# Feed-forward's first tokens prepared inside the mixer's last tiles: a two-layer diffusion backbone on one core

## Chip, core and metric

The kernel runs on 1 core of one Trainium2 chip. The metric is device time in microseconds (us) of one execution. Engines: TensorE (PE; its weight loads are PEld), VectorE (DVE), ScalarE (ACT), GpSimd (POOL), SyncE (SP). DMAs are issued by SP and POOL here, each into its own queue.

## What is computed

The part that matters of the reference, with 1024 tokens of width 1024:

```python
if even:
    hx = _modulate(x, mx[0], mx[1])
    hc = _modulate(ctx, mc[0], mc[1])
    yx, yc = _attn_gmlp_mixer(hx, hc, cos, sin, w_in[i], attn_sink[i], gm_gain[i],
                              gm_w_s[i], gm_b_s[i], w_out[i], advance_ctx)
    x = x + mx[2] * yx
    x = x + mx[5] * _swiglu(_modulate(x, mx[3], mx[4]), ffn_w_gate[i], ffn_w_up[i], ffn_w_down[i])
else:
    x = x + mx[2] * _multiscale_pool(_modulate(x, mx[0], mx[1]), pool_w[i], pool_scale[i])
    x = x + mx[5] * _moe_swiglu(...)
```

`_modulate` is an RMS norm with a shift and a scale; the mixer ends with a product by `w_out` (1024 x 1024), `_swiglu` is `(silu(h @ w_gate) * (h @ w_up)) @ w_down` with 2816 hidden features. After both layers comes a last norm.

## The kernel before

The program is a row of phases: modulation, input projection, attention, mixer output, dense feed-forward, pooling, routing, experts, output. Each phase is a block in which the five engines run their own instruction streams, tied by semaphores. At its end all engines drain and meet in a barrier, the phase's semaphores are cleared, and they meet again (`phase_semaphores`, L102).

Products are made of fp32 numbers split in two: a rounded part and the rest (`hi`, `lo`), with three products (hi hi, hi lo, lo hi) for one. ScalarE rounds, VectorE subtracts.

`mixer_output_phase` (from L864) first makes the remaining modulation vectors, turns the gating weights, rounds and splits `w_out` and makes 8 gating products with `v_gm`. Then it walks 8 tiles of 128 tokens. For tile t TensorE turns tile t+1 (`turn`, 4 transposes) and projects tile t (`project`: 2 halves of 512 columns with 24 products of 128x128 by 128x512 each, L1032 to L1034). VectorE (`add`) multiplies by the gate and adds the tile of x; ScalarE (`norm`) takes squares, the root, and after VectorE's reciprocal writes the normed rows. ScalarE's order is: copies of tile t+1 (`round_cat`), then the norm of tile t. Normed rows of tiles 0 to 3 stay in SBUF (`x_first`), those of tiles 4 to 7 are stored to `xn` in DRAM. POOL stores the new x of every tile (`x2`, L971) and `xn` (L973), and at the end waits for the last landings (L975). SP loads tile t of x into one of two buffers once the stores of tile t-2 landed.

`expert_mlp_phase` (from L1766) is used for the dense feed-forward and for the experts. The feed-forward has 2 passes of 512 tokens and 11 chunks of 256 hidden features. Ahead of the first pass `turn_rows` turns 4 tiles in 8 steps of one 128-wide stripe each (L2089), `ready_tokens` on ScalarE applies scale and shift (L2306) and rounds (L2309), `split_tokens` on VectorE takes the rest (L2475). After them in ScalarE's stream come `round_g` and `round_u` of chunk 0 (L2262), in VectorE's `rest_g` and `rest_u` (L2413). TensorE's `hidden` waits for the split tokens and the split weights of chunk 0, then makes 96 products of 512 columns for a chunk. SP asks for the weights of chunk 0 and 1 and for `w_down` of chunk 0 as soon as the phase begins (L1961, L1963, L1969). POOL loads the second pass's tokens once the first are turned, and tables for the pooling phase (L2047).

Of the kernel before, what the change touches and what calls it, by code (L numbers as in the profile page):

```python
# [37 lines left out]
VEC_ROWS = 2 * len(REST_VECTORS)  # L38

# [824 lines left out]
def mixer_output_phase(nc, b_ada, gm, dram, keep):  # L864
# [4 lines left out]
    with ctx:  # L869
# [20 lines left out]
        first = sb("first", [VEC_ROWS, 2, P])  # L890
        vec_bias = sb("vec_bias", [VEC_ROWS, 512])
        vec = sb("vec", [VEC_ROWS, 512])
        w_s = sb("w_s", [P, GM_GROUPS, P])
        w_s_t = sb("w_s_t", [P, GM_GROUPS, P])
        bias = sb("bias", [P, GM_GROUPS])
        gain = sb("gain", [P, GM])
        eps = sb("eps", [P, 1])
        v_sum, root, rstd = sb("v_sum", [P, TX]), sb("root", [P, TX]), sb("rstd", [P, TX])
        cat_hi = [sb(f"cat_hi{i}", [P, KD, P], R) for i in range(2)]
        cat_lo = [sb(f"cat_lo{i}", [P, KD, P], R) for i in range(2)]  # L900
        gated = sb("gated", [P, D])
        x_new = [sb(f"x_new{i}", [P, D]) for i in range(2)]

        x_norm = [keep["x_first"][:, t, :] for t in range(TILES_PASS)] + [sb(f"x_norm{i}", [P, D])[:, :] for i in range(2)] * 2
        ssum, sroot, srstd = (sb(n, [P, TX]) for n in ("ssum", "sroot", "srstd"))
# [14 lines left out]
        x_st = [sem(f"x_st{i}") for i in range(2)]  # L920
# [8 lines left out]

        block = ctx.enter_context(nc.Block())  # L930
# [3 lines left out]
        def _(sp):  # L934
# [27 lines left out]
        def _(pool):  # L962
# [6 lines left out]
            for t in range(TX):  # L969
                pool.wait_ge(x_normed, t + 1)  # L970
                pool.dma_start(dram["x2"][t * P:(t + 1) * P, :], x_new[t % 2][:, :]).then_inc(x_st[t % 2], 16)  # L971
                if t >= TILES_PASS:
                    pool.dma_start(dram["xn"][t * P:(t + 1) * P, :], x_norm[t]).then_inc(x_st[t % 2], 16)  # L973
            for i in range(2):
                pool.wait_ge(x_st[i], stores(TX - 2 + i))  # L975

        @block.tensor
        def _(pe):
# [41 lines left out]

            def project(t):
# [6 lines left out]
                for half in range(2):  # L1028
                    bank = y_ps[2 * (t % 2) + half]
# [14 lines left out]
        def _(act):  # L1044
# [8 lines left out]
            round_w(0)  # L1053
            for i in range(2):
# [15 lines left out]
            def norm(t):  # L1070
                act.wait_ge(x_ok, t + 1)
                if t < TILES_PASS:
                    act.wait_ge(vec_mm, 1)
                elif t >= TILES_PASS + 2:
# [7 lines left out]

            round_cat(0)
            for t in range(TX):
                if t + 1 < TX:
                    round_cat(t + 1)
                norm(t)

        @block.vector
        def _(dve):  # L1090
# [69 lines left out]
            for half in range(2):  # L1160
                dve.wait_ge(gate_mm, half + 1)
                dve.tensor_copy(keep["gate0"][:, half * 512:(half + 1) * 512], gate_ps[half][:, :]).then_inc(gate_ok, 1)
            for t in range(TX):
                if t + 1 < TX:
                    rest_cat(t + 1)
                add(t)
# [599 lines left out]
def expert_mlp_phase(nc, name, shape, weights, columns, ident, rows_of, y_rows, table, aside=None, gate_row=None, results=None, y_out=None, last_stored=None, x_rows=None):  # L1766
# [19 lines left out]
    with ctx:  # L1786
# [12 lines left out]

        gu_hi = [sb(f"gu_hi{i}", [P, KD, 2, CHUNK_FF], R) for i in range(2)]  # L1800
        gu_lo, raw_gu = zip(*(in_place(f"gu_lo{i}", [P, KD, 2, CHUNK_FF]) for i in range(2)))
# [3 lines left out]
        d_hi = [sb(f"d_hi{i}", [P, FB, D], R) for i in range(2)]  # L1805
        d_lo, raw_d = zip(*(in_place(f"d_lo{i}", [P, FB, D]) for i in range(2)))
        if x_rows is None:
            x_rows = sb("x_rows", [P, TILES_PASS, D])

        x = sb("x", [P, KD, 2, TOKENS], R)  # L1810

# [29 lines left out]


# [108 lines left out]
        def _(sp):  # L1951
# [37 lines left out]
            load_in(0, 0, 0, expert_of(0))  # L1989
# [3 lines left out]
        def _(pool):  # L1993
# [65 lines left out]
            if table is None:  # L2059
                each_pass(pool, one_pass)  # L2060
# [12 lines left out]
        def _(pe):  # L2073
# [175 lines left out]
            for k in range(KD):  # L2249
                turn_rows(0, k)  # L2250
# [3 lines left out]
        def _(act):  # L2254
# [124 lines left out]
            if table is None:  # L2379
                ready_tokens(0)  # L2380
# [13 lines left out]
        def _(dve):  # L2394
# [124 lines left out]
            def one_pass(p, width, narrow):  # L2519
# [7 lines left out]
                def step(c, par, share=2, rest_next=True):  # L2527
# [64 lines left out]
            for k in range(KD):  # L2592
                split_tokens(0, k)
            if table is None:
# [6 lines left out]
def backbone(nc, a, tables, out):  # L2601
# [6 lines left out]
    with outer:  # L2608
# [23 lines left out]

        right, right_short, left, tokens_side = ExitStack(), ExitStack(), ExitStack(), ExitStack()
        with left:
            keep["attn_cols"] = left.enter_context(nc.sbuf_tensor("attn_cols", [P, 4, KD], F))
            keep["c_silu"] = left.enter_context(nc.sbuf_tensor("c_silu", [P, 2, KD], F))
            with right:
                with tokens_side:
# [12 lines left out]
                    for name, shape in (("pick", [P, 2 * VEC_ROWS - 1]), ("vec_part", [VEC_ROWS, 512]), ("u", [P, TX, D // 2]), ("v_gm", [P, TX, D // 2]), ("v_sums", [P, TX, 2])):  # L2651
# [118 lines left out]
```

## Time and profile before

| what | us |
|---|---|
| median of 3 runs | 3946.48 (3943.25 to 3946.82) |
| the profiled execution | 3940.43 |
| its span, first to last instruction | 3938.4 |
| TensorE matmul busy in the span | 3622.0 (92%) |
| VectorE busy | 2275.8 (58%) |
| ScalarE busy | 1662.4 (42%) |

The views used below: windows give busy times of each engine in a stretch of the span, with the granted TensorE clock (1.00 is the higher of its two levels, 0.50 the lower). A timeline row gives the start, the time from the first start to the last end of the instructions merged in it, engine, line, operation, tiles and count, and in brackets the idle time of the engine before it and what ended that. A row of a line's view gives for one engine and operation the count, shortest, median and longest duration in ns, and first and last start.

### The profile page before, as it was taken

The page shows a single profiled execution, that of the slowest core. Times are in us where ns is not written, and L with a number is a line of the kernel's source. Part 1 is how long each engine was busy: PE and PEld are TensorE (multiplying, and loading weights), DVE is VectorE, ACT ScalarE, POOL GpSimd, SP SyncE. Part 2 cuts the span into 40 slices and gives each one's busy share as a digit, 9 for nine tenths or more (in the row PEclk, how much of TensorE's full clock was granted, in tenths as well). Part 3 has the DMA queues.
Part 4 walks back from the last instruction along what each step waited for, and adds up shares of the span by engine and source line. Part 5 has one row for each costly group of instructions (what it writes and reads, how often), then busy time and mean ns, then how long its engine had stood idle before and what let it go on. Part 6 is the DMA issues. An engine that isn't in the chain of part 4 may idle for free. (4 is left out here: it accounts for less than half of the span.)

```text
span 3938.4 us, 61110 instructions
## 1 busy us (share of the span) xinstructions
PE 3622.0 (92%) x22550; PEld 3318.8 (84%) x22551; DVE 2275.8 (58%) x2997; ACT 1662.4 (42%) x1943; POOL 296.5 (8%) x247
## 2 busy tenths in 40 slices
PE   7989897999999865999999999989999899999995
PEld 4986576888888653989999999988899898998995
DVE  3557634444444364866655555558565697665665
ACT  4225524222322153754443343347443465444444
POOL 0006401000000001010010010000100100000001
PEclk8999998999999987999999999999999999999997
DMA  6513325332322134974454354459543665545553
GB/s 220 214 56 113 121 75 202 98 98 96 107 96 96 46 147 147 357 236 173 160 174 140 137 162 138 143 165 367 184 156 131 182 245 183 181 160 150 199 174 137
DMA packets 408821, 627.11 MB, mean 159 GB/s; under 512 B 18227, under 2 KB 332211, under 8 KB 408616
## 3 DMA queue, kind: packets, MB, share of 16 engines
q1 hardware_dynamic: 384136, 534.68, 39.1%
q0 software_dynamic: 24192, 88.98, 7.7%
q8 instruction: 88, 1.44, 0.2%
q14 instruction: 117, 0.96, 0.1%
q10 hardware_dynamic: 288, 1.05, 0.1%
HBM read 579.46 MB, written 46.15 MB: 159 GB/s over the span
## 5 line engine op out<-in xcount | busy, mean ns | idle before, releaser
L2413 DVE TENSOR_TENSOR moe_gu_lo<-moe_raw_gu_lo,moe_gu_hi 128x2048 fp32r<-128x2048 f32 x254 | 580.7, 2286 | 160.9 <-ACT moe_gu_hi L2262 160.5
L2262 ACT ACTIVATE moe_gu_hi<-moe_raw_gu_lo 128x2048 fp32r<-128x2048 f32 x254 | 485.9, 1914 | 276.6 <-DMA moe_raw_gu_lo<-in_moe_w_gate 224.2
L2102 PE MATMUL moe_g<-moe_x,moe_gu_hi 128*128 128x336 f32 (+4 forms) x1344 | 416.9, 310 | 29.0 <-issue 20.3
L2469 DVE SCALAR_TENSOR_TENSOR moe_y_t<-moe_y,moe_cols,moe_y_t 128x288 f32<-128x288 f32 (+4 forms) x728 | 372.6, 536 | 105.7 <-PE moe_y L2104 105.1
L2104 PE MATMUL moe_g<-moe_x,moe_gu_lo 128*128 128x336 f32 (+4 forms) x1344 | 415.3, 309 | 0.0
L2103 PE MATMUL moe_g<-moe_x,moe_gu_hi 128*128 128x336 f32 (+4 forms) x1344 | 415.2, 309 | 0.0
L2102 PE MATMUL moe_y<-moe_h,moe_d_hi 128*128 128x336 f32 (+4 forms) x1344 | 412.5, 307 | 2.8 <-DVE moe_y_t L2465 2.8
L2102 PE MATMUL moe_u<-moe_x,moe_gu_hi 128*128 128x336 f32 (+4 forms) x1344 | 410.2, 305 | 0.0
L2104 PE MATMUL moe_u<-moe_x,moe_gu_lo 128*128 128x336 f32 (+4 forms) x1344 | 410.0, 305 | 0.0
L2104 PE MATMUL moe_y<-moe_h,moe_d_lo 128*128 128x336 f32 (+4 forms) x1344 | 409.9, 305 | 0.0
L2103 PE MATMUL moe_u<-moe_x,moe_gu_hi 128*128 128x336 f32 (+4 forms) x1344 | 409.6, 305 | 0.0
L2103 PE MATMUL moe_y<-moe_h,moe_d_hi 128*128 128x336 f32 (+4 forms) x1344 | 409.5, 305 | 0.0
L2449 DVE TENSOR_TENSOR moe_h_full<-moe_h_full,moe_u 128x336 f32<-128x336 f32 (+4 forms) x168 | 80.4, 479 | 483.8 <-PE moe_u L2104 483.8
L2413 DVE TENSOR_TENSOR moe_d_lo<-moe_raw_d_lo,moe_d_hi 128x2048 fp32r<-128x2048 f32 x126 | 287.7, 2284 | 10.8 <-ACT moe_d_hi L2262 10.8
L2102 PEld LDWEIGHTS moe_g<-moe_x,moe_gu_hi 128*128 128x128 f32 x1344 | 259.1, 193 | 31.1 <-issue 31.1
L2294 ACT ACTIVATE moe_h<-moe_h_full 128x336 fp32r<-128x336 f32 (+5 forms) x196 | 87.0, 444 | 456.9 <-DVE moe_h_full L2449 456.9
L2103 PEld LDWEIGHTS moe_g<-moe_x,moe_gu_hi 128*128 128x128 f32 x1344 | 258.4, 192 | 0.0
L2104 PEld LDWEIGHTS moe_g<-moe_x,moe_gu_lo 128*128 128x128 f32 x1344 | 258.4, 192 | 0.0
L2102 PEld LDWEIGHTS moe_y<-moe_h,moe_d_hi 128*128 128x128 f32 x1344 | 253.7, 189 | 3.5 <-DVE moe_y_t L2465 3.5
L2102 PEld LDWEIGHTS moe_u<-moe_x,moe_gu_hi 128*128 128x128 f32 x1344 | 254.0, 189 | 0.0
L2104 PEld LDWEIGHTS moe_u<-moe_x,moe_gu_lo 128*128 128x128 f32 x1344 | 253.3, 188 | 0.0
L2103 PEld LDWEIGHTS moe_u<-moe_x,moe_gu_hi 128*128 128x128 f32 x1344 | 253.2, 188 | 0.0
(388 smaller groups left out, 8169.3 us busy)
## 6 DMA issues: line engine op xcount, KB each, us to landing
moe_raw_gu_lo<-in_moe_w_gate SPq DMA_DIRECT2D x127, 1024.0 KB, 4.9
moe_raw_gu_lo<-in_moe_w_up SPq DMA_DIRECT2D x127, 1024.0 KB, 7.1
moe_raw_d_lo<-in_moe_w_down SPq DMA_DIRECT2D x126, 1024.0 KB, 5.0
ffn_raw_gu_lo<-in_ffn_w_gate SPq DMA_DIRECT2D x22, 1024.0 KB, 5.4
ffn_raw_gu_lo<-in_ffn_w_up SPq DMA_DIRECT2D x22, 1024.0 KB, 7.9
ffn_raw_d_lo<-in_ffn_w_down SPq DMA_DIRECT2D x22, 1024.0 KB, 4.9
proj_w_mod<-in_w_ada POOLq DMA_DIRECT2D x10, 2048.0 KB, 9.9
att_w_mod<-in_w_ada SPq DMA_DIRECT2D x10, 2048.0 KB, 7.8
```

The lines of the kernel that those rows point to most:

```text
L2102: pe.matmul(bank[:, 0:width], wh, moving[:, 0, 0:width], start=start, stop=False)
L2103: pe.matmul(bank[:, 0:width], wh, moving[:, 1, 0:width], start=False, stop=False)
L2104: return pe.matmul(bank[:, 0:width], wl, moving[:, 0, 0:width], start=False, stop=stop)
L2262: act.activation(hi[par][:, :, :], raw[par][:, :, :], ACT.Copy).then_inc(rounded, 1)
L2294: act.activation(h[par][:, f, 0, 0:width], h_full[:, f, 0:width], ACT.Copy).then_inc(h_rounded, 1)
L2413: dve.tensor_tensor(lo[par][:, :, :], raw[par][:, :, :], hi[par][:, :, :].bitcast(F), ALU.subtract).then_inc(split, 1)
L2449: dve.tensor_tensor(h_full[:, f, 0:width], h_full[:, f, 0:width], up, ALU.mult)\
L2469: dve.scalar_tensor_tensor(y_t[:, db, 0:cols], y_ps[db % 4][:, 0:cols], gate, y_t[:, db, 0:cols], ALU.mult, ALU.add).then_inc(y_added, 1)
```

## The change

The first 512 tokens are turned, modulated, rounded and split inside the mixer's tiles 4, 5 and 6: step 0 ahead of the second half of tile 4's products, step 1 ahead of the first and 2 and 3 ahead of the second half of tile 5's, 4 and 5 and then 6 and 7 in the same way in tile 6. The turned stripes go to the two PSUM banks of the gating products, the split tokens to the place in SBUF where the feed-forward reads them. SP loads the feed-forward's first `w_gate` and `w_up` chunk in the mixer, behind x tiles 0 and 1. The rows are stored from SP, and the mixer doesn't wait for the last landings: POOL's and VectorE's streams of the feed-forward do, before the first use of that memory. At the head of the feed-forward the counts of turned, rounded and split tokens are raised without work. Buffers move: `x_new` and the late `x_norm` into the memory of `v_gm` (so SP's first x load waits for the gating products), `gated` over `w_s`, `w_s_t` over `mod_sum` (so its copy waits for the vector sums), small ones to the other end of SBUF; in the shared feed-forward function `x` and the first `gu_lo` stand behind the `w_down` buffers.

```diff
@@ mixer_output_phase @@
+        TOKENS_AT = {4: ((), (0,)), 5: ((1,), (2, 3)), 6: ((4, 5), (6, 7))}
+        x_st = keep["x_st"]
+        tok_ps = [b.rearrange("p t h -> p (t h)") for b in gm_ps]
...
+            def store(t):
+                sp.wait_ge(x_normed, t + 1)
+                sp.dma_start(dram["x2"][t * P:(t + 1) * P, :], x_new[t % 2][:, :]).then_inc(x_st[t % 2], 16)
+                if t >= TILES_PASS:
+                    sp.dma_start(dram["xn"][t * P:(t + 1) * P, :], x_norm[t]).then_inc(x_st[t % 2], 16)
+
+            sp.wait_ge(mixed, GM_GROUPS)
             for t in range(TX):
                 if t >= 2:
+                    store(t - 2)
 
                     sp.wait_ge(x_st[t % 2], stores(t - 2))
-                    sp.wait_ge(x_normed, t - 1)
                 sp.dma_start(x_new[t % 2][:, :], x_tiles[t]).then_inc(x_ld[t % 2], 16)
                 if t == 1:
+                    for side, w in enumerate(ffn_w):
+                        sp.dma_start(keep["ffn_first_raw"][:, :, side, :],
+                                     w[0, 0:D, 0:CHUNK_FF].rearrange("(k p) f -> p k f", p=P)).then_inc(keep["ffn_first_ld"], 16)
                     sp.wait_ge(vec_ok, 1)
...
+            for t in range(TX - 2, TX):
+                store(t)
             sp.wait_ge(mod_st, 32)
...
-            for t in range(TX):
-                pool.wait_ge(x_normed, t + 1)
-                pool.dma_start(dram["x2"][t * P:(t + 1) * P, :], x_new[t % 2][:, :]).then_inc(x_st[t % 2], 16)
-                if t >= TILES_PASS:
-                    pool.dma_start(dram["xn"][t * P:(t + 1) * P, :], x_norm[t]).then_inc(x_st[t % 2], 16)
-            for i in range(2):
-                pool.wait_ge(x_st[i], stores(TX - 2 + i))
...
+            def turn_tokens(k):
+
+                if k == 0:
+                    pe.wait_ge(x_normed, TILES_PASS)
+                if k >= 2:
+                    pe.wait_ge(tok_whole, k - 1)
+                for t in range(TILES_PASS):
+                    x = pe.transpose(tok_ps[k % 2][:, t * P:(t + 1) * P], keep["x_first"][:, t, k * P:(k + 1) * P],
+                                     keep["ident"][:, :])
+                x.then_inc(tok_turned, 1)
...
                 for half in range(2):
+                    if t in TOKENS_AT:
+                        for k in TOKENS_AT[t][half]:
+                            turn_tokens(k)
...
+            act.wait_ge(vec_mm, 1)
...
+            def ready_tokens(k):
+
+                if k == 0:
+                    act.wait_ge(gate_ok, 1)
+                act.wait_ge(tok_turned, k + 1)
+                act.activation(ffn_x_raw[:, k, 1, :], tok_ps[k % 2][:, :], ACT.Identity, scale=ffn_cols[:, 0, k:k + 1],
+                               bias=ffn_cols[:, 1, k:k + 1]).then_inc(tok_whole, 1)
+                act.wait_ge(tok_whole, k + 1)
+                act.activation(ffn_x[:, k, 0, :], ffn_x_raw[:, k, 1, :], ACT.Copy).then_inc(tok_rounded, 1)
+
             round_cat(0)
             for t in range(TX):
                 if t + 1 < TX:
                     round_cat(t + 1)
+                for ks in TOKENS_AT.get(t, ()):
+                    for k in ks:
+                        ready_tokens(k)
                 norm(t)
...
             for t in range(TX):
                 if t + 1 < TX:
                     rest_cat(t + 1)
+                for ks in TOKENS_AT.get(t, ()):
+                    for k in ks:
+                        split_tokens(k)
                 add(t)
                 norm(t)
@@ expert_mlp_phase @@
-            load_in(0, 0, 0, expert_of(0))
+            if early is None:
+                load_in(0, 0, 0, expert_of(0))
+            else:
+
+                sp.wait_ge(early["ffn_first_ld"], 32)
+                sp.sem_inc(g_loaded[0], 16)
+                sp.sem_inc(u_loaded[0], 16)
             each_pass(sp, one_pass)
...
             if table is None:
+                for stored in early["x_st"]:
+                    pool.wait_ge(stored, X_STORED)
                 each_pass(pool, one_pass)
...
-            for k in range(KD):
-                turn_rows(0, k)
+            if early is None:
+                for k in range(KD):
+                    turn_rows(0, k)
+            else:
+                pe.sem_inc(x_turned, KD)
             each_width(pe, "pe", one_pass)
...
             if table is None:
-                ready_tokens(0)
+                act.sem_inc(x_whole, KD)
+                act.sem_inc(x_rounded, KD)
             round_g(0, 0, 0)
             round_u(0, 0, 0)
...
                         dve.wait_ge(y_turned, p * KD + T0)
+                        if early is not None and p == 0:
+                            for stored in early["x_st"]:
+                                dve.wait_ge(stored, X_STORED)
...
-            for k in range(KD):
-                split_tokens(0, k)
-            if table is None:
+            if table is not None:
+                for k in range(KD):
+                    split_tokens(0, k)
+            else:
+                dve.sem_inc(x_split, KD)
                 rest_g(0, 0, 0)
                 rest_u(0, 0, 0)
```

## Rows read from the trace of the kernel before

**Rows 1.** Windows: length; PE, PEld, DVE, ACT, POOL busy; granted clock; DMA share; GB/s

```profile
440.00:460.00 20.00, 18.68 (x107) 12.40 (x106) 15.35 (x38) 10.80 (x30) 11.15 (x8) 1.00 0.01 1
506.00:600.30 94.30, 93.98 (x408) 75.49 (x408) 27.83 (x44) 24.21 (x40) 5.39 (x10) 0.98 0.24 90
600.30:629.10 28.80, 5.64 (x32) 4.95 (x32) 10.49 (x14) 17.22 (x23) 8.59 (x12) 0.66 0.66 227
629.10:700.00 70.90, 70.83 (x304) 58.51 (x305) 32.23 (x27) 25.52 (x22) 0.84 (x1) 0.97 0.52 179
```

**Rows 2.** Timeline of TensorE across the phase boundary: start, length, line, operation

```profile
599.82 0.40 PE L1034 MATMUL mix_y_ps<-mix_w_hi,mix_cat_lo 128*128 128x512 f32 x1
...
629.17 0.77 PE L2102 MATMUL ffn_g<-ffn_x,ffn_gu_hi 128*128 128x512 f32 x1 [9.49 <-issue]
...
633.14 0.39 PE L2102 MATMUL ffn_g<-ffn_x,ffn_gu_hi 128*128 128x512 f32 x1
```

**Rows 3.** Timeline of ScalarE across the phase boundary

```profile
604.02 0.29 ACT L1079 ACTIVATE mix_sroot<-mix_ssum,mix_eps 128x1 f32<-128x1 f32 x1
604.54 1.15 ACT L1081 ACTIVATE mix_x_norm<-mix_x_new,mix_srstd 128x1024 f32<-128x1024 f32 x1 [0.23 <-DVE mix_srstd L1138]
614.20 0.78 ACT L2306 ACTIVATE ffn_h_full<-ffn_g,ffn_cols 128x512 f32<-128x512 f32 x1 [8.51 <-PE ffn_g L2089]
...
624.85 3.69 ACT L2262 ACTIVATE ffn_gu_hi<-ffn_raw_gu_lo 128x2048 fp32r<-128x2048 f32 x2
```

**Rows 4.** Timeline of POOL and SP across the phase boundary

```profile
605.98 0.53 POOL L971 DMA_DIRECT2D scratch_x<-mix_x_new  x1 [10.14 <-ACT mix_x_norm L1081]
...
612.54 0.38 SPq L1961 DMA_DIRECT2D ffn_raw_gu_lo<-in_ffn_w_gate  x1
```

**Rows 5.** Views by line: POOL's wait and drains, SP's drain, its load

```profile
L975 POOLq EVENT_SEMAPHORE  x1: 17/17/17, 610.3 to 610.3; - x1
L869 POOLq DRAIN  x1: 1038/1038/1038, 610.5 to 610.5; - x1
L1786 POOLq DRAIN  x1: 12557/12557/12557, 1363.1 to 1363.1; - x1
L122 SPq DRAIN  x1: 123/123/123, 30.3 to 30.3; - x1
28.94 1.29 SPq L2648 DMA_DIRECT2D w_first_raw<-in_w_in  x1
```

**Rows 6.** Views by tile: issue and landing of x_new, then landing of xn

```profile
L953 SPq DMA_DIRECT2D mix_x_new<-in_x x8: 328/342/1438, 477.4 to 587.5; - x8
DMA to landing us min/median/max: 2.9/3.2/11.5
...
DMA to landing us min/median/max: 3.8/7.5/19.2
```

**Rows 7.** Timeline at the boundary from attention to mixer

```profile
469.69 0.42 DVE L786 COPY att<-att_out_ps 128x256 f32<-128x256 f32 x1 [1.42 <-PE att_out_ps L740]
470.84 0.37 SPq L935 DMA_DIRECT2D mix_w_s<-in_gm_w_s  x1
```

**Rows 8.** Timelines of VectorE, TensorE and ScalarE in the mixer's tiles

```profile
554.15 1.29 DVE L1129 TENSOR_TENSOR mix_gated<-mix_y_ps,gate 128x512 f32<-128x512 f32 x2 [4.35 <-PE mix_y_ps L1034]
565.79 1.29 DVE L1129 TENSOR_TENSOR mix_gated<-mix_y_ps,gate 128x512 f32<-128x512 f32 x2 [4.34 <-PE mix_y_ps L1034]
553.96 0.60 PE L1018 MATMUL mix_turn_ps<-ident,u 128*128 128x128 f32 x4
591.66 0.40 PE L1032 MATMUL mix_y_ps<-mix_w_hi,mix_cat_hi 128*128 128x512 f32 x1
592.36 0.40 PE L1032 MATMUL mix_y_ps<-mix_w_hi,mix_cat_hi 128*128 128x512 f32 x1
558.45 1.15 ACT L1081 ACTIVATE x_first<-mix_x_new,mix_srstd 128x1024 f32<-128x1024 f32 x1 [0.23 <-DVE mix_srstd L1138]
571.66 0.58 ACT L1067 ACTIVATE mix_cat_hi<-mix_turn_ps 128x512 fp32r<-128x512 f32 x1
```

More of the change, by code:

```diff
@@ L38 @@
 VEC_ROWS = 2 * len(REST_VECTORS)
+FFN_X_FROM = 80 * 1024
 KD = D // P
@@ L888, in mixer_output_phase @@
         w_lo = sb("w_lo", [P, KD, D], R)
-        first = sb("first", [VEC_ROWS, 2, P])
+        first = ctx.enter_context(nc.sbuf_tensor("mix_first", [VEC_ROWS, 2, P], F, side="right"))
         vec_bias = sb("vec_bias", [VEC_ROWS, 512])
         vec = sb("vec", [VEC_ROWS, 512])
+        gated = nc.alloc_sbuf_tensor_at("mix_gated", [P, D], F, offset=nc.sbuf_base)
         w_s = sb("w_s", [P, GM_GROUPS, P])
-        w_s_t = sb("w_s_t", [P, GM_GROUPS, P])
-        bias = sb("bias", [P, GM_GROUPS])
+        w_s_t = nc.alloc_sbuf_tensor_at("mix_w_s_t", [P, GM_GROUPS, P], F, offset=keep["x_first_at"] + TILES_PASS * D * 4)
         gain = sb("gain", [P, GM])
-        eps = sb("eps", [P, 1])
-        v_sum, root, rstd = sb("v_sum", [P, TX]), sb("root", [P, TX]), sb("rstd", [P, TX])
+        bias, eps, v_sum, root, rstd, ssum, sroot, srstd = (
+            ctx.enter_context(nc.sbuf_tensor(f"mix_{n}", [P, w], F, side="right"))
+            for n, w in (("bias", GM_GROUPS), ("eps", 1), ("v_sum", TX), ("root", TX), ("rstd", TX), ("ssum", TX),
+                         ("sroot", TX), ("srstd", TX)))
         cat_hi = [sb(f"cat_hi{i}", [P, KD, P], R) for i in range(2)]
         cat_lo = [sb(f"cat_lo{i}", [P, KD, P], R) for i in range(2)]
[L901 to L905, printed above, removed]
+        x_new, x_late = ([nc.alloc_sbuf_tensor_at(f"mix_{n}{i}", [P, D], F, offset=keep["v_gm_at"] + (2 * j + i) * D * 4)
+                          for i in range(2)] for j, n in enumerate(("x_new", "x_norm")))
+        x_norm = [keep["x_first"][:, t, :] for t in range(TILES_PASS)] + [x_late[i][:, :] for i in range(2)] * 2
+        TOKENS_AT = {4: ((), (0,)), 5: ((1,), (2, 3)), 6: ((4, 5), (6, 7))}
+        ffn_x, ffn_x_raw, ffn_cols = keep["ffn_x"], keep["ffn_x_raw"], keep["ffn_cols"]
         gm_ps = [ps(f"gm{i}", [P, TX, HEAD]) for i in range(2)]
@@ L919, in mixer_output_phase @@
                              "s_rstd", "x_normed"))
-        x_st = [sem(f"x_st{i}") for i in range(2)]
+        x_st = keep["x_st"]
+        tok_turned, tok_whole, tok_rounded, tok_split = (sem(n) for n in ("tok_turned", "tok_whole", "tok_rounded", "tok_split"))
+        tok_ps = [b.rearrange("p t h -> p (t h)") for b in gm_ps]
         def stores(t):
@@ L928, in by_feature @@
             return keep["att"][:, :, t * P:(t + 1) * P] if half == 0 else turn_ps[t % 2][:, :, :]
+        assert nc.sbuf_base <= keep["ffn_x_at"] and keep["ffn_x_at"] + KD * 2 * (TOKENS + CHUNK_FF) * 4 <= nc.sbuf_top
         block = ctx.enter_context(nc.Block())
@@ L1763, in _, with expert_mlp_phase @@
                 dve.scalar_tensor_tensor(x[t], x[t], rstd[:, t:t + 1], gain[:, :], ALU.mult, ALU.mult).then_inc(done, 1)
-def expert_mlp_phase(nc, name, shape, weights, columns, ident, rows_of, y_rows, table, aside=None, gate_row=None, results=None, y_out=None, last_stored=None, x_rows=None):
+def expert_mlp_phase(nc, name, shape, weights, columns, ident, rows_of, y_rows, table, aside=None, gate_row=None, results=None, y_out=None, last_stored=None, x_rows=None, early=None):
     F, R = mybir.dt.float32, mybir.dt.float32r
@@ L1798, in expert_mlp_phase @@
         sem = phase_semaphores(nc, ctx, name)
+        if x_rows is None:
+            x_rows = sb("x_rows", [P, TILES_PASS, D])
         gu_hi = [sb(f"gu_hi{i}", [P, KD, 2, CHUNK_FF], R) for i in range(2)]
-        gu_lo, raw_gu = zip(*(in_place(f"gu_lo{i}", [P, KD, 2, CHUNK_FF]) for i in range(2)))
+        second = in_place("gu_lo1", [P, KD, 2, CHUNK_FF])
+        d_hi = [sb(f"d_hi{i}", [P, FB, D], R) for i in range(2)]
+        d_lo, raw_d = zip(*(in_place(f"d_lo{i}", [P, FB, D]) for i in range(2)))
+        if early is not None:
+            assert nc.sbuf_base == early["ffn_x_at"], (nc.sbuf_base, early["ffn_x_at"])
+        x = sb("x", [P, KD, 2, TOKENS], R)
+        gu_lo, raw_gu = zip(in_place("gu_lo0", [P, KD, 2, CHUNK_FF]), second)
+        if early is not None:
+            x, raw_gu = early["ffn_x"], (early["ffn_first_raw"], raw_gu[1])
         g_hi, u_hi = ([w[:, :, side, :] for w in gu_hi] for side in range(2))
@@ L1804, in expert_mlp_phase @@
         raw_g, raw_u = ([w[:, :, side, :] for w in raw_gu] for side in range(2))
[L1805 to L1810, printed above, removed]
         h_full = sb("h_full", [P, FB, TOKENS])
@@ L1840, in expert_mlp_phase @@
         y_done, y_added, y_turned, y_left, y_right = (sem(n) for n in ("y_mm", "y_add", "y_t2", "y_l", "y_r"))
+        X_STORED = 16 * (TX - TILES_PASS + TILES_PASS // 2) if early is not None else 0
         gate_loaded = sem("gate_ld") if table is not None else None
@@ L2630, in backbone @@
         named = outer.enter_context(nc.semaphore("named"))
+        keep["x_st"] = [outer.enter_context(nc.semaphore(f"x_st{i}")) for i in range(2)]
+        keep["ffn_first_ld"] = outer.enter_context(nc.semaphore("ffn_first_ld"))
         right, right_short, left, tokens_side = ExitStack(), ExitStack(), ExitStack(), ExitStack()
```

25 lines of the change are left out of this document (18 added, 7 removed).

## Prediction

> **What bounds the kernel now.** I read the stages first [rows 1]. While the mixer's output projection runs (506 to 600.3 us) TensorE is busy 93.98 of 94.30 us, and from 629.1 us on 70.83 of 70.90. Between them lie 28.8 us with 5.64 us of TensorE work. Whatever shortens that hole moves all that follows, because the feed-forward behind it stands on TensorE alone. The change works on this hole and on the tiles just before it.
>
> TensorE's timeline [rows 2] gives the edges: the last product of the mixer starts at 599.82, the first product of the feed-forward at 629.17. The other engines' timelines say what the hole is made of. The last product ends at 599.82 + 0.40 = 600.22; VectorE's add and the norm follow, and ScalarE's last norm copy runs 604.54 to 605.69 [rows 3]. POOL stores the last rows from 605.98, waits for their landing until 610.3, drains for 1.04 us more, and the next phase begins at 612.54 [rows 4, 5]. Then ScalarE makes rounded tokens of turned ones, 8 steps from 614.20, and comes to the first weights only at 624.85, though they were asked for at 612.54 [rows 3, 4]. From there it is 4.32 us (round, split, first product) to 629.17. So three pieces: 5.5 us of add and norm, 6.85 us from the norm's end to the next phase (605.69 to 612.54), 12.3 us from there to the weights' rounding. Then 4.32 us that stay.
>
> **The change, part by part.**
>
> *Boundary.* Stores now come from SP, nobody waits in the mixer for the last landing, and POOL has nothing to drain. New path from the norm's end: a wait on SP (about 0.2 us, my estimate from POOL's 0.29 between 605.69 and 605.98 [rows 3, 4]), two store issues at 0.34 us [rows 6] plus small gaps, 0.8 us; SP's drain 0.12 [rows 5]; the barrier. The barrier is read where nothing else was pending, between attention and mixer: last copy ends 470.11, next phase starts 470.84 [rows 7], 0.73 us. Sum 1.85 us where 6.85 stood: 5.0 us gained. Bounds: SP's drain followed a load that was just issued (28.94 plus 1.29, drain at 30.3, 0.12 us [rows 5]), never a store. If a store holds it, up to the landing (610.3 minus 606.0, about 4.3 us) comes back; if POOL's share of the barrier shrinks too, 0.3 us more is gained. I take the SP row, being the same engine and queue.
>
> *Tokens and first weights gone from the feed-forward's head.* At its start only a few semaphore counts are left, so ScalarE can round the first weights about 0.2 us after the phase begins, where it took 12.3 us (612.54 to 624.85). 12.1 us gained. The weights lie there since some 90 us: SP asks for them behind x tiles 0 and 1, once the gating products are through, which come before the first projection at 506 us.
>
> *Turns in the mixer's tiles.* One step turns 4 x 128x128. Its price in a full stream: a tile takes 565.79 - 554.15 = 11.64 us, 48 products take 16 x 0.70 = 11.20 [rows 8], so the one turn in it costs 0.44. Eight steps: 3.5 us, wholly on the path, as TensorE has no gap there. Upper bound: all at the lower clock, twice that, 7 us; the mixer's clock is 0.98 in the mean [rows 1], so 3.5.
>
> *ScalarE's part of it.* 8 x 1.33 us (614.20 to 624.85 [rows 3]) of Identity and Copy, 10.7 us in tiles 4 to 6, where it is busy 24.21 of 94.3 us in all [rows 1]. That work is hidden, but its order makes waits: the bank of step k is free only when step k-2 was read. Count from the end of a tile's products on TensorE, 0.19 before VectorE's add (553.96 and 554.15 [rows 8]). ScalarE is done with norm and the next tile's copies at 571.66 + 0.52 - 565.79 + 0.19 = 6.6 us. Tile 4: TensorE comes to step 0 at 0.44 + 5.60 = 6.0; tile 3's norm is done at 558.45 + 1.15 - 553.96 = 5.6; no wait, margin 0.4. Tile 5: steps 1 and 2, then step 3 at 6.9 needs step 1 read, 6.6 + 0.78 = 7.4: wait 0.5. Tile 6: step 6 at 6.9 needs step 4 read at 7.4: 0.5; step 7 at 7.85 needs step 5 at 7.4 + 1.33 = 8.75: 0.9. Sum 1.9 us. Bounds: 0 (ScalarE's copies a little earlier) to 3 x 1.33 = 4.0 (each wait one whole step). I take 1.9. The last split ends near 12.7 us in tile 6, whose products end at 14.8: 2 us cover for VectorE's add. Were it gone, only the norm of tile 6 would be later, as tile 7's products wait for the add of tile 5.
>
> *Moved past queues.* SP in order: x tile t's load stands behind the stores of tile t-2, as its own wait for them did before. From a tile's products' end: 5.4 to the norm, 0.8 issue, landing 3.8, load 0.34 and landing 3.2 [rows 6], 13.6 us, with two tiles, 23.3 us, to use: free. ScalarE's norm of tiles 6 and 7 waits for the same landing as before. SP's first x load now waits for the gating products (the buffer is the old gate input): it is needed at the end of tile 0, 12 us after 506: free. POOL's wait for landed stores and VectorE's later one lie beside chunk 0: free. The copy of the turned gate weights waits for the vector sums, which TensorE makes ahead of them anyway: free. Identity after Sqrt loads no table (604.02, then 614.20 with nothing between [rows 3]): free. Chunk 1's weights are asked for at the phase's start as before (then 613.9), without 2 MB ahead of them, and needed 24 us after the first product: free. Other placements have no price of their own here.
>
> *Sum.* 5.0 + 12.1 - 3.5 - 1.9 = 11.7 us. The first product comes at about 617.5 instead of 629.17. It starts cold in both: 9 products from 629.17 to 633.14 took 0.44 us each against 0.23 [rows 2, 8], so nothing changes there. The profiled execution took 3940.43 us (3938.4 of span and 2.0 around it), which becomes 3928.7; it is 6 us below the median of the runs shown, 3946.48, which becomes **3934.8**.
>
> **A rule weighed.** Rows first: the last stores were waited for from 605.98 to 610.3, and the drain came on top [rows 4, 5]. The Trainium skill, "DMA: Bandwidth & Descriptors", section on issuing engines that are not separate DMA queues, has it that changing the engine only saves the time to issue. By this rule alone the boundary gains 2 x (0.53 - 0.34) = 0.4 us and not 5.0, and the sum is 7.1. I side with the rows, because the landing stays as long and merely has no waiter left.
>
> **Rivals.**
>
> *SP's drain waits for the landing* of the last stores, as POOL's did for 12.56 us at the end of the feed-forward [rows 5]. For it: that row, and that no row shows SP draining behind a store. Against it: 0.12 us behind a load. It gives back about 4.3 us: 3939.1, within the bound of no change.
>
> *The clock falls at the new waits.* Each of the three waits in tiles 5 and 6 would be followed by a cold start, 9 x (0.44 - 0.23) = 1.9 us as at 629.17, 5.7 in all: gain 6.0, 3940.5. For it: both cold starts of the trace follow idle time. Against it: attention's stretch from 440 to 460 us, with 1.3 us of gaps at clock 1.00 [rows 1]. The Trainium skill, "TensorE: Matmul & The Clock Gate", section on oscillation in real kernels, tells of groups of products that start cold again after each wait; that would be this rival.
>
> *SP's chain becomes the bound (slower).* Place: x tiles 2 to 7, each behind the stores of tile t-2. With landing L a round takes 9.8 + L against 23.3 us, so from L = 13.5 us each of three rounds loses the excess; at 17.4 the gain is eaten, beyond 20 the kernel is over 0.2% slower. The slowest landing of that tensor is 19.2 [rows 6] (behind crowded transfers): 3 x 5.7 = 17 us lost, 3952. Against it: the minimum of 3.8 for a lone store, and a DMA share of only 0.24 in that stage [rows 1].
>
> **How the numbers follow.** A measurement of this kernel can tell about 0.2%, 7.9 us, from no change: the line lies at 3938.6. Forecast (gain 9 to 14): 0.76. SP's drain: 0.09. Clock: 0.08. SP's chain: 0.03. A larger gain than 14 or another small loss not seen here: 0.04, half each. Faster: 0.76 less 0.02 for noise, plus 0.02 and 0.02 from the edge of the two small rivals, 0.78; slower 0.03; same 0.19. Range: up from the forecast with no waits in the tiles and the lowest of the runs shown (3946.48 - 3943.25 = 3.2 below the median): 3934.8 - 1.9 - 3.2 = 3929.7, taken as 3929; up to the clock rival and a little more, 3941.5.
>
> **What would show it.** Right: first feed-forward product near 617.5 us after the start; 32 turns between the mixer's products, TensorE waits of about 0.5, 0.5 and 0.9 us before steps 3, 6 and 7; last norm near 611.0; next phase 1.9 us behind it; ScalarE's first work there a weight rounding. Wrong: SP's drain of several us; a clock below 1.00 in tiles 5 to 7; x loads that VectorE's add waits for; or any stage behind the first feed-forward product longer than before.

## The result and the profile after

The changed kernel takes 3929.0 us in the median of 6 runs (3924.01 to 3933.51), beside 3946.32 us for the kernel before in 6 runs (3943.25 to 3953.57). The ratio is 0.9954, with a 95% interval of 0.9941 to 0.9967: faster by 0.46%, more than the 0.2% that can be told from no change. The predicted time, 3934.8, is 5.8 us too high, and the measured one lies on the lowest edge of the range (3929 to 3941.5): these runs show 17.3 us gained where 11.7 were forecast.

| what | before | after |
|---|---|---|
| the profiled execution, us | 3940.43 | 3927.85 |
| its span | 3938.4 | 3926.1 |
| first product of the feed-forward, from the span's start | 629.17 | 617.34 |
| feed-forward stage, barrier to barrier | 764.1 | 751.9 |
| mixer stage, barrier to barrier | 141.4 | 140.9 |
| experts stage, barrier to barrier | 2375.1 | 2375.3 |

So the profiled executions differ by 12.6 us, and nearly all of it lies in the two stages where the change was made. The windows by stage of the changed kernel, cut at its own edges, answer to [rows 1] (length; PE, PEld, DVE, ACT, POOL busy; granted clock; DMA share; GB/s):

```profile
507.00:605.40 98.40, 96.44 (x440) 79.09 (x440) 33.52 (x52) 34.67 (x56) 0.00 (x0) 0.98 0.28 103
605.40:617.30 11.90, 0.00 (x0) 0.00 (x0) 4.96 (x6) 6.87 (x7) 1.76 (x4) 0.58 0.47 161
617.30:700.00 82.70, 82.66 (x357) 68.34 (x358) 35.39 (x32) 28.64 (x25) 6.74 (x8) 0.98 0.56 195
```

The hole of 28.8 us has become one of 11.9 with no TensorE work in it; the mixer's stretch before it has 32 instructions more on TensorE (440 against 408) and 10.5 us more on ScalarE. TensorE's timeline, as in [rows 2]:

```profile
604.91 0.39 PE L1063 MATMUL mix_y_ps<-mix_w_hi,mix_cat_lo 128*128 128x512 f32 x1
617.34 0.77 PE L2165 MATMUL ffn_g<-ffn_x_early,ffn_gu_hi 128*128 128x512 f32 x1 [12.05 <-DVE ffn_gu_lo L2480]
...
621.17 0.40 PE L2165 MATMUL ffn_g<-ffn_x_early,ffn_gu_hi 128*128 128x512 f32 x1
```

The first product waits last for the split of the weights. As before, the first 9 products behind the hole are cold, that is, they run at about the lower granted clock: 617.34 to 621.17 at 0.53, 3.83 us; 629.17 to 633.14 at 0.50, 3.97 us before. ScalarE's and SP's timelines over the same stretch, as in [rows 3, 4]:

```profile
609.62 1.15 ACT L1109 ACTIVATE mix_x_norm<-mix_x_new,mix_srstd 128x1024 f32<-128x1024 f32 x1 [0.23 <-DVE mix_srstd L1179]
613.01 3.71 ACT L2328 ACTIVATE ffn_gu_hi<-ffn_first_raw 128x2048 fp32r<-128x2048 f32 x2 [2.24 <-PEq L2137]
```

```profile
610.79 0.32 SPq L960 DMA_DIRECT2D scratch_x<-mix_x_new  x1
611.16 0.43 SPq L962 DMA_DIRECT2D scratch_xn<-mix_x_norm  x1
613.13 0.40 SPq L2016 DMA_DIRECT2D ffn_raw_gu_lo<-in_ffn_w_gate  x1
```

The norm ends at 610.77, SP issues two stores, and at 613.01 ScalarE already rounds the weights: 2.24 us from the norm's end, where 19.16 us stood (605.69 to 624.85). The view of the phase's closing line for SP, the answer to [rows 5], has its drain right behind the two stores:

```profile
L871 SPq DRAIN  x1: 7/7/7, 611.8 to 611.8; - x1
```

It took 7 ns, and the stores had not landed by then: the views by tile give the `xn` stores 3.6 to 3.9 us from issue to landing, and POOL's first work in the next phase, which reads these rows again, had to wait for that landing until 615.53:

```profile
615.53 2.21 POOL L2756 DMA_DIRECT2D x_first<-scratch_xn  x4 [142.95 <-DMA scratch_xn<-mix_x_norm]
```

The price of the turns is in the tiles. VectorE multiplies every tile by the gate, the first half of `add`, once TensorE is through with the tile; from one such gate multiplication to the next is the time of a tile. Of the kernel before, the last one, and then of the changed kernel:

```profile
600.26 1.29 DVE L1129 TENSOR_TENSOR mix_gated<-mix_y_ps,gate 128x512 f32<-128x512 f32 x2 [6.95 <-PE mix_y_ps L1034]
```

```profile
554.61 1.29 DVE L1170 TENSOR_TENSOR mix_gated<-mix_y_ps,gate 128x512 f32<-128x512 f32 x2 [4.05 <-PE mix_y_ps L1063]
...
566.44 1.29 DVE L1170 TENSOR_TENSOR mix_gated<-mix_y_ps,gate 128x512 f32<-128x512 f32 x2 [3.26 <-PE mix_y_ps L1063]
...
579.79 1.29 DVE L1170 TENSOR_TENSOR mix_gated<-mix_y_ps,gate 128x512 f32<-128x512 f32 x2 [2.18 <-PE mix_y_ps L1063]
...
594.45 1.29 DVE L1170 TENSOR_TENSOR mix_gated<-mix_y_ps,gate 128x512 f32<-128x512 f32 x2 [2.17 <-PE mix_y_ps L1063]
605.33 1.29 DVE L1170 TENSOR_TENSOR mix_gated<-mix_y_ps,gate 128x512 f32<-128x512 f32 x2 [6.62 <-PE mix_y_ps L1063]
```

TensorE's timeline has the three waits ahead of a turning step:

```profile
572.61 0.60 PE L1043 MATMUL mix_gm_ps<-ident,x_first 128*128 128x128 f32 x4
573.61 0.66 PE L1043 MATMUL mix_gm_ps<-ident,x_first 128*128 128x128 f32 x4 [0.40 <-ACT ffn_x_raw L1116]
...
586.13 0.39 PE L1063 MATMUL mix_y_ps<-mix_w_hi,mix_cat_lo 128*128 128x512 f32 x1
586.96 0.66 PE L1043 MATMUL mix_gm_ps<-ident,x_first 128*128 128x128 f32 x4 [0.43 <-ACT ffn_x_raw L1116]
588.28 0.66 PE L1043 MATMUL mix_gm_ps<-ident,x_first 128*128 128x128 f32 x4 [0.67 <-ACT ffn_x_raw L1116]
```

Tiles 4, 5 and 6 take 11.83, 13.35 and 14.66 us, a tile without these steps 11.34; tile 7, in which no further tile is turned, takes 10.88 (11.21 before). VectorE's add never waits for x or for its own splits, only for TensorE. From start to start, less the 0.44 of a step or the 0.23 of a product ahead of it, TensorE waits 0.56, 0.60 and 0.88 us before steps 3, 6 and 7, each time for ScalarE to read the PSUM bank that the step is to fill.

One number was in no step of the prediction: a tile without these steps took 11.63 us before and takes 11.34 now, with the same instructions.

### The profile page after: what moved, and what is told of

It reads as the page before. It is cut to its first block and busy times, and to the rows that moved or that the text cites. A ratio compares the mean times of both kernels' runs of the same rounds, so it can differ in the third digit from the quotient of the medians.

```text
span 3926.1 us, 61098 instructions
## 1 busy us (share of the span) xinstructions
PE 3614.0 (92%) x22550; PEld 3312.8 (84%) x22551; DVE 2276.1 (58%) x2997; ACT 1662.5 (42%) x1943; POOL 293.9 (7%) x235
## 5 line engine op out<-in xcount | busy, mean ns | idle before, releaser
L2167 PEld LDWEIGHTS moe_y<-moe_h,moe_d_lo 128*128 128x128 f32 x1344 | 253.3, 188 | 0.0
```

Source lines behind the costliest of these rows:

```text
L2167: return pe.matmul(bank[:, 0:width], wl, moving[:, 0, 0:width], start=False, stop=stop)
```

## The experiments

Three further jobs followed, the first two on one chip and the third on another, each with its own runs of the kernel before; a ratio compares within one job.

**The level: both kernels once more.** The first comparison shows 17.3 us between its medians, the profiles 12.6. Either the change has an effect that one profile misses, or the level of the runs moved. No edit.

> The kernel before, unchanged, to see one of its usual executions stage by stage. Theory A (the profiled execution of before was a low one): ratio 1.000, a time of 3943 to 3947 us, and against the trace of before some 3 to 6 us more, in stages that the change doesn't touch (projection, attention, experts), while the mixer's tile of 11.64 us and the hole of 28.9 us between mixer and feed-forward are as they were. Theory B (the new placement in the expert phase is worth 5 us): ratio 1.000 too, but the extra time, if any, lies in the experts alone.

> The changed kernel, unchanged, in the same job as the kernel before. Theory A: 12 to 13 us under the kernel before if executions of both are drawn alike (0.9968), more only if the kernel before draws slow ones here too. Theory B: 17 to 18 us under it (0.9955), with an expert phase some 5 us shorter than in the kernel before of this job.

The kernel before: 3940.64 us in 12 runs, ratio 1.0 [0.9991, 1.0008] to itself; its 29 other runs in this job have the median 3941.36 and reach from 3934.07 to 3947.47. So it did not come to the 3943 to 3947 us that were expected. The changed kernel: 3930.46, ratio 0.9974 [0.9966, 0.9983], 10.9 us less. The two profiles repeat the stretch across the boundary: from VectorE's last gate multiplication to the first feed-forward product 28.9 us before (600.26 to 629.17 in the first pair) and 12.0 after. So the mechanism repeats to a tenth of a us, while an execution scatters by some 6 us to either side. Scatter alone hardly explains the level of the first comparison: its six runs of the kernel before all lie at 3943.25 or above, as only 29 of the 80 runs in the three later jobs do; six out of six would be chance about once in 600 times (an estimate from these counts). What held the kernel before higher there, and not the changed one, stays open.

**The experts' buffers.** The change also moves two buffers in the function that the experts share, whose stage is 60% of the time. Edit, in the changed kernel: for the experts, `gu_lo0` is placed where it stood before.

```diff
+        if early is None:
+            zero = in_place("gu_lo0", [P, KD, 2, CHUNK_FF])
...
-        gu_lo, raw_gu = zip(in_place("gu_lo0", [P, KD, 2, CHUNK_FF]), second)
+        if early is not None:
+            zero = in_place("gu_lo0", [P, KD, 2, CHUNK_FF])
+        gu_lo, raw_gu = zip(zero, second)
```

> The changed kernel with the expert phase's buffers in their old order (first gu_lo ahead of the second one, x behind the w_down buffers); the feed-forward keeps the new order. Theory A: the same as the changed kernel, within 2 us. Theory B: about 5 us slower than the changed kernel.

3927.98 us, 0.9966 [0.9953, 0.9979]; the experts stage takes 2376.5 us, in the run of the changed kernel beside it 2376.4. The 5 us that theory B asked for are not there.

**The place of the mixer's stationary operand.** The mixer's products hold the concatenated halves (`cat_hi`, `cat_lo`) as the 128x128 operand. Their address is what is tried here: they began at byte 131936 of each partition before, 32 past a multiple of 64, and begin at 126656 now, 64 past a multiple of 128. First edit, in the kernel before: 32 bytes of padding, which moves them to a multiple of 128.

```diff
+        sb("pad", [P, 8])
         cat_hi = [sb(f"cat_hi{i}", [P, KD, P], R) for i in range(2)]
```

> The kernel before with 32 bytes of padding ahead of the mixer's four cat buffers, the stationary operands of its projection, which moves them from 32 past a multiple of 64 bytes to a multiple of 64. If the place of these buffers is what made the mixer's products of the changed kernel shorter (0.227 us apart against 0.233): tile period 11.34 us instead of 11.64, eight tiles 2.4 us shorter, ratio 0.9994. If it is something else (the streams beside it, the moving weights): 11.64 us and ratio 1.000.

The tiles take 11.44 us, between the two:

```profile
531.74 1.29 DVE L1130 TENSOR_TENSOR mix_gated<-mix_y_ps,gate 128x512 f32<-128x512 f32 x2 [4.15 <-PE mix_y_ps L1035]
543.18 1.29 DVE L1130 TENSOR_TENSOR mix_gated<-mix_y_ps,gate 128x512 f32<-128x512 f32 x2 [4.15 <-PE mix_y_ps L1035]
```

The time, 3941.65 us with ratio 1.0001 [0.9992, 1.001], can't show 1.3 us. That left part of the gain open, so two more kernels: the changed one with its halves moved back to 32 past a multiple of 64 (byte 124640: 32 bytes of padding in front, and the bias vector elsewhere, so that they and four buffers ahead of them lie some 2 KB lower), and the kernel before with 96 bytes of padding, which gives it the changed kernel's 64 past a multiple of 128 (byte 132032).

```diff
-        vec_bias = sb("vec_bias", [VEC_ROWS, 512])
+        vec_bias = nc.alloc_sbuf_tensor_at("mix_vec_bias", [VEC_ROWS, 512], F, offset=keep["ffn_x_at"])
...
+        sb("pad", [P, 8])
         cat_hi = [sb(f"cat_hi{i}", [P, KD, P], R) for i in range(2)]
```

```diff
+        sb("pad", [P, 24])
         cat_hi = [sb(f"cat_hi{i}", [P, KD, P], R) for i in range(2)]
```

> The changed kernel with the bias vector moved out of the way and 32 bytes of padding ahead of the concatenated halves, so that the stationary operand of the mixer's first product stands at a byte that is 32 past a multiple of 64, as in the kernel before; the instructions are the same. If that place is what made the mixer's products 0.2333 us apart in the kernel before and 0.2267 us in the changed one, the first tiles of this kernel take 11.63 us each again (11.34 in the changed kernel), and it is about 2.3 us slower than that. If the shorter products come from anything else in the new layout, the tiles stay at 11.34 us.

> The kernel before with 96 bytes of padding, so that the concatenated halves begin 64 past a multiple of 128, as they do in the changed kernel. If that is the place that counts, tiles take 11.34 us, as in the changed kernel; if only the distance from a multiple of 64 counts, 11.44 us, as with 32 bytes of padding; if place does not count, 11.63 us.

Both came out as the place demands. VectorE's timeline, first of the changed kernel with its halves moved back, then of the kernel before with 96 bytes:

```profile
530.34 1.29 DVE L1171 TENSOR_TENSOR mix_gated<-mix_y_ps,gate 128x512 f32<-128x512 f32 x2 [4.33 <-PE mix_y_ps L1064]
541.97 1.29 DVE L1171 TENSOR_TENSOR mix_gated<-mix_y_ps,gate 128x512 f32<-128x512 f32 x2 [4.34 <-PE mix_y_ps L1064]
```

```profile
529.96 1.29 DVE L1130 TENSOR_TENSOR mix_gated<-mix_y_ps,gate 128x512 f32<-128x512 f32 x2 [4.08 <-PE mix_y_ps L1035]
541.34 1.29 DVE L1130 TENSOR_TENSOR mix_gated<-mix_y_ps,gate 128x512 f32<-128x512 f32 x2 [4.09 <-PE mix_y_ps L1035]
```

11.63 us in the changed kernel, 11.38 and from the fifth tile on 11.34 in the kernel before: the slower tile follows the address, not the kernel. The streamed weights `w_hi` and `w_lo` begin at the same bytes in all these kernels (50880 and 83648), so it is not theirs. The first of the two took 3928.43 us, 0.9966 [0.9954, 0.9977], 1.9 us above the changed kernel in its job (3926.54), which is within the scatter. The second had one run, 3947.39 us, whose experts stage was some 10 us longer than in the profile of the kernel before (2385.7 against 2375.1), so its time says nothing; its mixer stage is 139.4 us where the kernel before had 141.4.

**Boundary and head apart.** Edit, in the changed kernel: the first tokens are turned, rounded and split at the feed-forward's head again; the stores and the early weights stay as changed.

```diff
-                    if t in TOKENS_AT:
-                        for k in TOKENS_AT[t][half]:
-                            turn_tokens(k)
...
-            if early is None:
-                for k in range(KD):
-                    turn_rows(0, k)
-            else:
-                pe.sem_inc(x_turned, KD)
+            for k in range(KD):
+                turn_rows(0, k)
```

> The changed kernel with the first 512 tokens turned, rounded and split at the head of the feed-forward again; early weights, stores from SP and the placement stay. Theory A (the two parts add up: 5.0 us from the boundary, 12 us from the head, less what the tiles grow by): from the last tile's add to the first feed-forward product 23.8 us (28.9 in the kernel before, 11.9 in the changed one), tiles of 11.34 us throughout; about 7 us under the kernel before (0.9982). Rival (stores from SP and early weights give nothing by themselves): 28.9 us and ratio 0.9994 or more.

VectorE's last gate multiplication and the first feed-forward product, from the two engines' timelines:

```profile
597.55 1.29 DVE L1164 TENSOR_TENSOR mix_gated<-mix_y_ps,gate 128x512 f32<-128x512 f32 x2 [6.62 <-PE mix_y_ps L1060]
```

```profile
621.68 0.77 PE L2156 MATMUL ffn_g<-ffn_x_early,ffn_gu_hi 128*128 128x512 f32 x1 [9.49 <-issue]
```

24.13 us, with tiles of 11.34 throughout. Of the 28.9 us before, 4.8 go with the boundary, and 12.1 more (24.13 to 12.01) with the head. The time is 3934.71 us, 0.9983 [0.9974, 0.9992]. The intervals of this kernel, of the next two and of the changed one overlap, so this split rests on the profiles.

**The landing, waited for on SP.** Edit, in the changed kernel: SP waits for the last landings before the phase ends.

```diff
             for t in range(TX - 2, TX):
                 store(t)
+            for i in range(2):
+                sp.wait_ge(x_st[i], stores(TX - 2 + i))
```

> The changed kernel with SP waiting for the last landings at the end of the mixer. Theory A (nobody's wait for the landing is what the boundary gained): from the last tile's add to the first feed-forward product 15 us instead of 11.9, some 3 us slower than the changed kernel. Rival (the drain or the issue on SP made the difference, not the landing): 11.9 us.

VectorE's and TensorE's timelines, and SP's drain:

```profile
604.90 1.29 DVE L1172 TENSOR_TENSOR mix_gated<-mix_y_ps,gate 128x512 f32<-128x512 f32 x2 [6.62 <-PE mix_y_ps L1065]
```

```profile
620.08 0.77 PE L2167 MATMUL ffn_g<-ffn_x_early,ffn_gu_hi 128*128 128x512 f32 x1 [15.21 <-DVE ffn_gu_lo L2482]
```

```profile
L871 SPq DRAIN  x1: 7/7/7, 614.6 to 614.6; - x1
```

The first product comes 15.18 us behind the last gate multiplication in place of 12.01: SP reaches its drain at 614.6 instead of 611.8, and the landing, which the changed kernel lets nobody wait for, costs 3.2 us. Time 3933.13 us, 0.9972 [0.9963, 0.9981].

**The same stores from POOL.** Edit, in the changed kernel: POOL stores the rows as before, but waits for no landing.

```diff
-            for t in range(TX - 2, TX):
-                store(t)
...
+            for t in range(TX):
+                pool.wait_ge(x_normed, t + 1)
+                pool.dma_start(dram["x2"][t * P:(t + 1) * P, :], x_new[t % 2][:, :]).then_inc(x_st[t % 2], 16)
+                if t >= TILES_PASS:
+                    pool.dma_start(dram["xn"][t * P:(t + 1) * P, :], x_norm[t]).then_inc(x_st[t % 2], 16)
```

> The changed kernel with the stores issued by POOL again, and no wait for the landings in the mixer. Theory A (POOL's drain lasts until its stores landed, as it did for 12.6 us at the end of the feed-forward, SP's does not): 16.4 us from the last tile's add to the first feed-forward product, with a POOL drain of 4 to 5 us. Rival (a drain of POOL takes about 1 us whatever is in flight): 13.3 us. If SP and POOL are alike: 12.1 us.

The first product comes 16.08 us behind the last gate multiplication:

```profile
603.82 1.29 DVE L1166 TENSOR_TENSOR mix_gated<-mix_y_ps,gate 128x512 f32<-128x512 f32 x2 [6.62 <-PE mix_y_ps L1059]
```

```profile
619.90 0.76 PE L2161 MATMUL ffn_g<-ffn_x_early,ffn_gu_hi 128*128 128x512 f32 x1 [16.12 <-DVE ffn_gu_lo L2476]
```

POOL's timeline has its last stores, and the view of the phase's closing line its drain:

```profile
609.54 0.53 POOL L984 DMA_DIRECT2D scratch_x<-mix_x_new  x1 [9.81 <-ACT mix_x_norm L1105]
610.07 0.53 POOL L986 DMA_DIRECT2D scratch_xn<-mix_x_norm  x1
```

```profile
L871 POOLq DRAIN  x1: 4432/4432/4432, 609.9 to 609.9; - x1
```

With no wait in the program, POOL's drain lasts 4.43 us, to 614.4, about when its last store lands (3.8 us from issue to landing in the view by tile). So it takes both parts. The kernel before, less the 12.1 us of the head, would stand at 16.8 (an estimate, 28.9 less 12.1); leaving out the wait alone makes that 16.1, moving the stores to SP alone 15.2, and both together 12.0, because SP's drain takes 7 ns behind the same stores. Time 3932.53 us, 0.9979 [0.997, 0.9988].

**The turns spread out.** The three waits come from two steps in a row, which need a bank that ScalarE has not read. Edit, in the changed kernel: at most one step ahead of a half, over tiles 4 to 7, but for the pair 5 and 6 ahead of tile 7's first half. VectorE's timeline follows.

```diff
-        TOKENS_AT = {4: ((), (0,)), 5: ((1,), (2, 3)), 6: ((4, 5), (6, 7))}
+        TOKENS_AT = {4: ((), (0,)), 5: ((1,), (2,)), 6: ((3,), (4,)), 7: ((5, 6), (7,))}
```

> The changed kernel with the 8 turning steps spread thinner: step 0 and 1 as they were, 2 in the second half of tile 5, 3 and 4 in tile 6, 5, 6 and 7 in tile 7, so that each bank was read long before its next step. Theory A (three waits of 0.5, 0.5 and 0.9 us for ScalarE's order cost 1.9 us, eight turns 3.5 us): no wait of TensorE before a step; from tile 3's add to tile 7's add 48.4 to 48.8 us instead of 50.7; 2 us faster than the changed kernel. Rival (the 5.8 us that the tiles grew by are TensorE's own, turns and weight loads): 50.7 us as before.

```profile
552.97 1.29 DVE L1170 TENSOR_TENSOR mix_gated<-mix_y_ps,gate 128x512 f32<-128x512 f32 x2 [4.06 <-PE mix_y_ps L1063]
...
564.77 1.29 DVE L1170 TENSOR_TENSOR mix_gated<-mix_y_ps,gate 128x512 f32<-128x512 f32 x2 [3.23 <-PE mix_y_ps L1063]
...
577.06 1.29 DVE L1170 TENSOR_TENSOR mix_gated<-mix_y_ps,gate 128x512 f32<-128x512 f32 x2 [2.45 <-PE mix_y_ps L1063]
...
589.36 1.29 DVE L1170 TENSOR_TENSOR mix_gated<-mix_y_ps,gate 128x512 f32<-128x512 f32 x2 [2.45 <-PE mix_y_ps L1063]
...
601.67 1.29 DVE L1170 TENSOR_TENSOR mix_gated<-mix_y_ps,gate 128x512 f32<-128x512 f32 x2 [2.15 <-PE mix_y_ps L1063]
```

Tiles 5, 6 and 7 take 12.29, 12.30 and 12.31 us; tile 3's gate multiplication to tile 7's is 48.70 us where it was 50.72, and the stretch behind stays at 12.01. So the waits cost 2.0 us, and they are avoidable. The eight steps themselves cost 3.8 here too: three tiles of 11.34 and one of 10.88 would be 44.90. Time 3924.85 us, 0.9956 [0.9942, 0.9969]. Once more, with the changed kernel in the same job:

> The version with the turns spread over tiles 4 to 7, once more beside the kernel before: 2.0 us less than the changed kernel (the tiles 3 to 7 took 48.70 us in place of 50.72), so a ratio of about 0.9963 if the changed kernel's is 0.9968.

> The changed kernel in the same job as the spread version: ratio 0.9968 if its whole gain is the 12.3 us that its profile shows, 0.9974 as in the second job.

3924.83 us, 0.9961 [0.9947, 0.9974], beside 3926.54 us, 0.9963 [0.9949, 0.9976]. The times differ by 1.7 us, within their scatter; that the spread version is the better one rests on the profiles, where the same stretch takes 48.73 us in this second run of it.

## Where the prediction held and where it failed

The terms, as gains in the first product's time in the two first profiles (boundary: from the norm's end to the next phase; head: the tokens prepared there):

| term, us | predicted gain | measured gain | from |
|---|---|---|---|
| boundary | 5.0 | 4.8 | tokens late: 28.91 to 24.13 |
| head | 12.1 | 12.1 | 24.13 to 12.01 |
| eight turns | -3.5 | -3.8 | tiles 4 to 6, less the waits |
| three waits | -1.9 | -2.0 | 0.56, 0.60, 0.88 |
| place of the halves | none | 2.1 | six tiles 11.63 to 11.34, the last 11.21 to 10.88 |
| earlier start of the mixer's products | none | -1.1 | 506.24 to 507.34 |
| first tile | none | -0.2 | 13.01 to 13.25 |
| first product | 11.7 | 11.8 | 629.17 to 617.34 |

**The step that failed is the level.** The prediction set its sum against the profiled execution, which "becomes 3928.7", and then added 6 us to reach the level of the runs shown: "it is 6 us below the median of the runs shown, 3946.48, which becomes **3934.8**". That takes it that the changed kernel, too, would run 6 us above its profile. It did not: its median, 3929.0, is 1.1 us above its profiled execution (3927.85), where that of the kernel before is 5.9 above its own. Nor is that distance the kernel's usual one. Over the three later jobs 68 runs of the kernel before have the mean 3942.2 (median 3941.97), 17 of the changed kernel 3929.3 (median 3929.4): 12.9 us less. The profiled execution, at 3940.43, was nearer to the usual time than the three runs, and its own forecast of 3928.7 is close to what the median came to. Of the 17.3 us in the first comparison, 12.9 are thus what repeats, 1.2 more than the sum of 11.7, and 4.4 are the higher level of its runs of the kernel before, whose cause is open. The range's lower end had the same fault: it went down by 3.2 us, the distance of the lowest of three runs, where single executions of one kernel in one job lie 13.4 us apart.

**A term was missing too.** "Other placements have no price of their own here" was wrong: the place of the halves gains 2.1 us in the tiles, a term that the sum put at nothing. It is hidden in the first product's time (617.34, forecast 617.5) because the mixer's products began 1.1 us later: 0.8 of it is the earlier stages (SP's first load of the mixer is issued at 471.63 instead of 470.84), which the change doesn't touch. The other 0.3, between that load and the first product, is scatter as far as the profiles show: it takes 35.4 to 35.6 us in the four profiles with the mixer of before and 35.5 to 36.1 in the ten others. The first tile scatters too, from 12.8 to 13.5 us in kernels with the changed layout, with the clock that its first products get (0.50 over the first 9 of them in the profile of the changed kernel, 0.58 over the first 10 before). So that the first product came when it was forecast is luck, and the sum of the change's own terms is 13.2 us, not 11.7.

**What held.** Apart from these two, the parts of the change do what the prediction says, and their prices hold: 4.8, 12.1, 3.8 and 2.0 us for 5.0, 12.1, 3.5 and 1.9; the next phase began, by SP's first issue at 613.13, 2.36 us behind the norm's end instead of 1.9 (by that edge alone the boundary gains 4.5). SP's drain doesn't wait for the stores' landing (7 ns), so that rival fell; its price, some 4.3 us, is near the 4.1 that POOL's drain costs in the same place. The rival of the clock fell as well. The windows of the changed kernel over tiles 4 to 6 (columns as above) have the granted clock at 1.00, its upper level, across all three waits, the longest of which is 0.88 us:

```profile
552.00:564.00 12.00, 12.00 (x59) 9.92 (x58) 4.66 (x7) 4.97 (x8) 0.00 (x0) 1.00 0.25 92
564.00:577.40 13.40, 13.00 (x66) 10.71 (x65) 5.85 (x9) 7.50 (x12) 0.00 (x0) 1.00 0.35 124
577.40:592.00 14.60, 13.49 (x70) 10.94 (x69) 6.67 (x11) 8.79 (x14) 0.00 (x0) 1.00 0.31 118
```

The rival of SP's chain needed landings of 13.5 us; the views by tile have loads and stores of x at 4.6 at most.

The kernel with POOL's stores also tests the rule that was weighed. Changing the engine is worth 4.1 us here (16.08 less 12.01), because a phase's end waits for POOL's drain, which lasts until the landing, and not for SP's. The Trainium skill, "DMA: Bandwidth & Descriptors", section on issuing engines that are not separate DMA queues, says that a DMA runs on the same 16 DMA engines whichever engine starts it, and that issuing from several engines at once saves only the sequencer's time to issue. The prediction read it for a change of the issuing engine, and by that reading 0.4 us would be the whole difference. For the transfers themselves the traces agree: the `xn` stores land 3.6 to 3.9 us after their issue from SP and 3.8 from POOL.

## What to carry to other kernels

Forecast the difference, and do not carry the distance between three runs and a profile over to the changed kernel: here that distance (6 us) was larger than any error in the mechanism. In a program of phases, ask of the last transfers not only who waits for them but which engine issued them. When buffers move, compare their byte addresses as well as their sizes. Where two PSUM banks are filled in turn, leave the engine that reads them time between the steps.

## What was not expected of the hardware

The products of 128x128 by 128x512 in fp32 start 0.2333 us apart when the 128x128 operand begins 32 bytes past a multiple of 64 and 0.2267 us when it begins 64 past a multiple of 128 (700 and 680 ns for three); at a multiple of 128 they lay between, 0.229 in the mean. TensorE's timeline shows it, of the changed kernel with its halves moved back and then of the changed kernel itself, one group of three:

```profile
534.77 0.40 PE L1062 MATMUL mix_y_ps<-mix_w_hi,mix_cat_hi 128*128 128x512 f32 x1
...
535.47 0.40 PE L1062 MATMUL mix_y_ps<-mix_w_hi,mix_cat_hi 128*128 128x512 f32 x1
```

```profile
534.91 0.39 PE L1061 MATMUL mix_y_ps<-mix_w_hi,mix_cat_hi 128*128 128x512 f32 x1
...
535.59 0.39 PE L1061 MATMUL mix_y_ps<-mix_w_hi,mix_cat_hi 128*128 128x512 f32 x1
```

Why the address counts, and why a multiple of 128 is a little slower than 64 past it, stays open: only these three places were tried, and the halves are also written by ScalarE and VectorE. Nor is it explained why the kernel before, at 64 past a multiple of 128, took 11.38 us in three tiles before it came to 11.34. The other surprise is where much of the scatter of executions lies: in the 14 profiles taken the experts stage lasts from 2370.7 to 2385.7 us, a spread above the whole gain of this change. The slowest profiled execution with the old mixer (3947.39 us) and the slowest with the new one (3939.67) have it longest, at 2385.7 and 2383.7; why is open.
